# Norm, position biases and the first operand split in one block between two networks

### What does this kernel compute?

```python
def first_block(...):
    ...                                   # mixers and PEER layers
    return rmsnorm(hl, norm_f_g)

def rms_norm(x, g):
    xf = x.astype(jnp.float32)
    y = xf * lax.rsqrt(jnp.mean(xf * xf, axis=-1, keepdims=True) + NORM_EPS)
    return (y * g.astype(jnp.float32)).astype(x.dtype)

def head_bias(table, dist):
    return jnp.moveaxis(table[rel_bucket(dist)].astype(jnp.float32), -1, 0)

def second_block(...):
    h = x
    for i in range(DEPTH):
        h = h + 0.5 * swiglu(rms_norm(h, norm_g[i, 0]), ffn1_wi[i], ffn1_wo[i])
        ...                               # attentions with head_bias, branches
        lam = jnp.exp(jnp.sum(lp[0] * lp[1])) - jnp.exp(jnp.sum(lp[2] * lp[3])) + lam_init
        ...
    return rms_norm(h, final_norm)
```

### Which lines change?

The norm's block and the split's block go; what they did is recorded in the bias block, on the same engines' queues. The squares are made by two operations of 128x1024 rather than eight of 128x256, and summed to one chunk by VectorE, so the sum over features takes one product rather than eight. ScalarE makes the squares, copies the bias line, takes the root and the exponential, makes the high parts and then copies the ten turned pairs. VectorE adds the squares, fills `cmp_bias`, makes the sums for lambda, inverts the root, scales `h`, makes the low parts and ends with the copies into `cmp_bias`. `Split.scalar` waits for the scaled chunk; `high_of` and `scale_split` are gone.

```diff
@@ Split
         act.wait_ge(self.ready, c + 1)
-        self.high_of(act, k)
-
-    def high_of(self, act, k):
         if self.gain is not None:
...
-def scale_split(nc, name, h, pair, gain):
-
-    with stage(nc, name) as S:
-        split = Split(lambda c: h[:, c, 0:T], pair[0], pair[1], gain)
...
@@ bias_stage
-def bias_stage(nc, bias, cmp_bias, neg_lam, cols, dram):
+def bias_stage(nc, bias, cmp_bias, neg_lam, cols, dram, h, ones, gain_f, split):
...
+        stats = Statistics(h, ones, S.sb("rstd", [P, T]))
+        stats.open(S, S.ps("total", [P, 512]))
+        scaled = S.sem("scaled")
+        split.open(S, scaled)
         block = S.block()
...
             pe.matmul(line_acc[:, :], table[:, :], onehot[:, :], start=True, stop=True).then_inc(lined, 1)
+            stats.sum(pe)
             pe.wait_ge(exchange_in, 16)
...
         def _(act):
+            stats.square(act)
             act.wait_ge(lined, 1)
             act.activation(line[:, :], line_acc[:, :], ACT.Copy).then_inc(line_out, 1)
+            stats.root(act)
             act.wait_ge(dotted, 1)
             act.activation(dots[:, :, :], dots[:, :, :], ACT.Exp).then_inc(exped, 1)
+            act.wait_ge(cols_loaded, 16)
+            for c in range(KD):
+                split.scalar(act, c)
             for n in range(pairs):
...
         def _(dve):
             chain = Chain(dve, ordered)
+            stats.add(dve)
             chain(dve.memset(cmp_bias[:, :, :, :], NEG))
...
             dve.tensor_reduce(dots[:, :, :], prod[:, :, :, :], X_AXIS, ALU.add).then_inc(dotted, 1)
+            stats.invert(dve)
+            for c in range(KD):
+                dve.scalar_tensor_tensor(out=h[:, c, 0:T], in0=h[:, c, 0:T], scalar=gain_f(c), in1=stats.rstd[:, :],
+                                         op0=ALU.mult, op1=ALU.mult).then_inc(scaled, 1)
+            for c in range(KD):
+                split.vector(dve, c)
             dve.wait_ge(exped, 1)
...
@@ build
-    norm(nc, "norm_f", lambda c: h[:, c, 0:T], lambda c: h[:, c, 0:T], KD, T, ones, lambda c, s: cols[:, at + c:at + c + 1])
-    dump("h_first", h)
...
-            bias_stage(nc, bias, cmp_bias, neg_lam, cols2, dram)
...
-            scale_split(nc, "first_split", h, x_in, lambda c: cols2[:, at_in + c:at_in + c + 1])
+            bias_stage(nc, bias, cmp_bias, neg_lam, cols2, dram, h, ones, lambda c: cols[:, at + c:at + c + 1],
+                       Split(lambda c: h[:, c, 0:T], x_in[0], x_in[1], lambda c: cols2[:, at_in + c:at_in + c + 1]))
```

### What did one profiled run look like?

How to read it: one execution, slowest core, us unless ns; L and a number is a source line. 1 busy time by engine, 2 the same in 40 slices (tenths; PEclk the granted TensorE clock), 3 DMA queues, 4 the chain that set the end, 5 groups by cost and what they waited for, 6 DMA issues and landing times. The chain is left out here.

```text
span 4684.2 us, 74402 instructions
## 1 busy us (share of the span) xinstructions
PE 4087.9 (87%) x28286; PEld 3883.9 (83%) x28286; DVE 3273.8 (70%) x5799; ACT 2026.7 (43%) x3493; POOL 1150.1 (25%) x1007
## 2 busy tenths in 40 slices
PE   6777988879899997848999999699898989989798
PEld 4655887879899996738999999599787989978798
DVE  5865699668688886466987688566575676657566
ACT  4142333657533333324544444344463444446344
POOL 0000000657688883010049545100000000000000
PEclk8888998999999998978999999899898999989899
DMA  6403354998899994405876788455324545532453
GB/s 223 146 32 126 100 163 133 300 288 289 280 328 334 332 333 171 168 9 184 253 244 218 236 298 300 154 182 167 113 78 142 184 154 180 168 107 84 140 185 126
DMA packets 304585, 896.19 MB, mean 191 GB/s; under 512 B 62128, under 2 KB 97936, under 8 KB 303334
## 3 DMA queue, kind: packets, MB, share of 16 engines
q1 hardware_dynamic: 215094, 673.80, 42.7%
q0 software_dynamic: 55520, 201.60, 12.8%
q10 hardware_dynamic: 33616, 16.02, 1.3%
HBM read 834.92 MB, written 56.14 MB: 190 GB/s over the span
## 5 line engine op out<-in xcount | busy, mean ns | idle before, releaser
L153 DVE TENSOR_TENSOR weight_lo<-weight_ring,weight_hi 128x1024 fp32r<-128x1024 f32 x1084 | 1354.5, 1250 | 873.1 <-ACT weight_hi L148 856.4
L148 ACT ACTIVATE weight_hi<-weight_ring 128x1024 fp32r<-128x1024 f32 x1084 | 1141.7, 1054 | 1330.4 <-issue 683.6
L185 PE MATMUL pair0e_acc<-pair_xh,weight_hi 128*128 128x384 f32 (+1 forms) x1152 | 411.8, 357 | 21.5 <-ACT pair0e_gelu L2336 18.9
L185 PE MATMUL pair0e_acc<-pair_xl,weight_hi 128*128 128x384 f32 (+1 forms) x1152 | 400.2, 347 | 0.0
L185 PE MATMUL pair0e_acc<-pair_xh,weight_lo 128*128 128x384 f32 (+1 forms) x1152 | 399.6, 347 | 0.0
L185 PE MATMUL pair0e_acc<-pair0e_coef_hi,weight_hi 128*128 128x384 f32 x1024 | 343.2, 335 | 16.3 <-DVE pair0e_coef_lo L2067 16.3
L185 PE MATMUL pair0e_acc<-pair0e_coef_lo,weight_hi 128*128 128x384 f32 x1024 | 342.8, 335 | 0.0
L185 PE MATMUL pair0e_acc<-pair0e_coef_hi,weight_lo 128*128 128x384 f32 x1024 | 342.8, 335 | 0.0
L185 PE MATMUL peer10e_dot<-peer_xh,weight_hi 128*128 128x224 f32 (+1 forms) x1152 | 324.9, 282 | 8.3 <-DVE weight_lo L153 5.9
L185 PE MATMUL peer10e_dot<-peer_xl,weight_hi 128*128 128x224 f32 (+1 forms) x1152 | 318.0, 276 | 0.0
L185 PE MATMUL peer10e_dot<-peer_xh,weight_lo 128*128 128x224 f32 (+1 forms) x1152 | 318.0, 276 | 0.0
(11 more groups left out here) (617 smaller groups left out, 12376.2 us busy)
## 6 DMA issues: line engine op xcount, KB each, us to landing
weight_ring<-in_w_tiles SPq DMA_DIRECT2D x572, 512.0 KB
weight_ring<-in_peer_tiles SPq DMA_DIRECT2D x512, 512.0 KB
pair_acts<-pair0e_gelu SPq DMA_DIRECT2D x64, 384.0 KB
pair0e_act_in<-pair_acts SPq DMA_DIRECT2D x64, 384.0 KB
peer_acts<-peer10e_gelu SPq DMA_DIRECT2D x64, 224.0 KB
peer10e_act_in<-peer_acts SPq DMA_DIRECT2D x64, 224.0 KB
pair_coefs<-pair0e_G ACTq DMA_DIRECT2D x8, 1536.0 KB
pair0e_kept_in<-pair_coefs SPq DMA_DIRECT2D x64, 192.0 KB
```

What stands on the lines that cost most here:

```text
L148: act.activation(self.tile_of(self.hi, g), self.ring[:, g % RING, :], ACT.Copy).then_inc(self.hi_done, 2)
L153: dve.tensor_tensor(self.tile_of(self.lo, g), self.ring[:, g % RING, :], self.tile_of(self.hi, g).bitcast(F32), ALU.subtract).then_inc(sel ...
L185: last = pe.matmul(out, lhsT, rhs, start=start and i == 0, stop=stop and i == len(passes) - 1, **more)
```

### How long did it take before?

| | before |
|---|---|
| median of 3 runs | 4701.01 us |
| lowest, highest | 4680.74, 4704.79 us |
| the profiled execution, its own time | 4686.01 us |
| its span | 4684.2 us |
| PE (TensorE) busy | 4087.9 us, 87% |
| DVE (VectorE) busy | 3273.8 us, 70% |
| ACT (ScalarE) busy | 2026.7 us, 43% |
| 2985 to 2992 us: PE / DVE / ACT busy | 0.84 / 4.80 / 1.31 us |
| 2992 to 3036 us: PE / DVE / ACT busy | 18.23 / 8.78 / 10.99 us |
| granted TensorE clock there, and in 3036 to 3060 us | 0.66; 0.86 |
| first ffn_gu products, 3041.65 to 3045.91: each; start to start | 0.41 us; 0.21 us |
| ffn_gu products from 3046.12 on: each; start to start | 0.28 us; 0.12 us |
| bias block: line product starts; its copy; store issued; reload issued | 3007.46; 3009.39; 3010.00; 3011.51 us |

### Did it help?

The changed kernel took 4672.44 us (median of 4 runs, 4668.93 to 4676.64) beside 4697.84 us for the kernel before (median of 4, 4680.74 to 4704.79). The medians lie 25.4 us apart. The forecast was 4678 us, within 4660 to 4692.

The account below looks back on a forecast made before the run. No engine is full; a serial chain of short steps bounds the stretch between the networks. 12.9 us of earlier start and 4.56 of split make 17.5, with 1 to 2 of clock 19 us; forecast 4678 us, range 4660 to 4692.

Parts of the forecast that it names:

- The norm leaves the path: Bias block: the first table load is issued near 2990.5 us instead of 3003.40, norm running beside the chain; 12.9 us less.
- The split leaves it: Behind the bias chain, before the first ffn_gu product: the split's 4.56 us (3036.03 to 3040.59) drop out.
- Norm and split end before the bias lines are back from DRAM: Bias block: norm and split finish near 3008.5 us, some 2 us before the lines return near 3010.4.
- The clock: First feed-forward products: if shorter PE idle keeps the clock up, 22 save 0.09 us each; 1 to 2 us taken.
- Later stages don't take the gain back: After the changed code: later stages' waits for weights would take back the rest; with delayed swaps and high scatter, near 4703 us.
- The sum, 19 us: Whole kernel: 17.5 us from the earlier chain and dropped split, plus 1 to 2 us of clock; 19 us, 0.4%.
- The absolute time, 4678 us: Whole kernel: likeliest time 4678 us, the median of 4701 being high in a 24 us scatter around 4695.
- The forecast's strongest way to miss: Norm and split queued on ScalarE and VectorE delay ten swaps, later stages wait for weights, scatter falls high: near 4703 us.

### Why was the prediction right?

The main cause: the position biases are made by a chain that reads nothing of `h` (load tables, one product, store, reload, ten products), about 33 us long, and in the kernel before it stood behind the norm and ahead of the split, each in a block of its own. In one block it starts 0.87 us after the last residual update instead of 13.60 us. With the same block and the same operations but the norm recorded first, the stretch from the last update to the next network's first product was 45.47 us instead of 34.54 us: the overlap itself, not the number of blocks, carries 10.9 of the 17 us. Most of the rest is the split, 4.4 us; the shorter form of the norm and its saved block are worth 1.0 to 1.5 us where the norm is on the path (12.63 us with the norm first, against 13.60 and 14.13 us with it in its own block), and nothing where it is hidden.

- **The norm leaves the path, 12.9 us forecast.** The interval between the last residual update and the first table load fell by 12.73 us, from 13.60 to 0.87 us. With the norm alone back in its own block the stretch was 48.13 us, 13.6 us longer than in the changed kernel.
- **The split leaves it, 4.56 us forecast.** Measured 4.44 us (5.27 to 0.83 us between the last `cmp_bias` copy and the first product). With the split alone back in its own block it was 5.33 us again.
- **Norm and split end before the bias lines are back from DRAM, by an estimated 2 us.** They ended 2.9 us before the first of the ten products that turn the lines. ScalarE and VectorE were queued with both jobs and delayed nothing.
- **The clock, 1 to 2 us forecast for a shorter idle ahead of the feed-forward.** Right in kind, somewhat more in size: 2.17 us. The products went from 0.21 to 0.12 us apart, the two levels of 1.2 and 2.4 GHz; the granted clock in 3026 to 3050 us was 1.00. Eight useless products in the split's block of the kernel before gave the same 2.17 us, so it is the clock. The products followed 0.12 us apart from the start after 0.81, 1.82 and 1.86 us of idle, and 0.21 us apart after 6.30 and 6.39 us. But the full 2.17 us can't be counted on: with the norm recorded first, also after 1.86 us of idle, the products fell to 0.21 us apart after ten of them, and 1.5 of the 2.17 us were lost. The Trainium skill ("TensorE: Matmul & The Clock Gate", Part 1: The HAM clock gate) says that the slow level is the default and that activity releases it. The trace of the kernel before agrees: after the idle the products ran 0.21 us apart up to 3045.91 and 0.12 us apart from 3046.12 on.
- **Later stages don't take the gain back: shown for the first 196 us only.** From the first feed-forward product to the first product of the next projection (`in_cols`) it was 198.1 us before and 196.0 us after, and 195.9 us with the useless products: the 2.1 us are still there. To the end of the program they can't be followed. From the first feed-forward product to the end it was 1642.9 us before and 1643.7 us after, and 1641.7 to 1646.2 us over all six traces, so a later loss of this size is neither shown nor ruled out.
- **The sum, 19 us.** The traces give 16.96 + 2.17 = 19.1 us, the whole 21 us with an interval of 12 to 29 us. Beside the median of the 20 later runs of the kernel before, 4691.25 us, the changed kernel is 18.8 us faster.
- **The absolute time, 4678 us.** It was 4672.44 us, 5.6 us lower. The mis-sized step was the drop expected from the median known at the time, 4701.01 us: 23 us were allowed, 19 for the change and, by subtraction, 4 for that median's place in its scatter, and 28.6 us came. That the median was high was right in kind: 20 more runs of the kernel before had one of 4691.25 us.
- **The forecast's strongest way to miss**, that the merged queues of ScalarE and VectorE delay the ten turning products, was not seen: these took 11.55 us after and 11.63 us before, and the first of them waited for the reload alone.

Less sure is the whole of the kernel with the norm alone put back: it took 1.0 times the time of before (0.999 to 1.0009), where its trace leaves 5.6 us of gain. The norm's place in the stretch is shown by the trace; why that kernel's whole shows no gain is open.

### What carries over to other kernels?

Between two stages that fill the chip, look for a chain of loads and short steps that doesn't read what the last stage made, and start it beside the steps that end that stage. Here the norm and the split were the shorter part and vanished behind the chain; the order in each engine's queue decided it, more than the number of blocks. Check in the trace that the shared engines end their other job before the chain's longest DMA is back. A stretch of 17 us in 4700 is read from the trace between two fixed events: 20 runs of one kernel spread over 15.6 us (4684.51 to 4700.06).

### What did the runs show of the hardware that was not expected?

The time ahead of the changed code varied between profiled runs by 18.5 us, about as much as the change is worth: the last residual update ended between 2987.15 us (one block, norm first) and 3005.64 us (split back). A part of it lies in the first network's odd layer. The views of 2020 to 2060 us (columns as above), first of the kernel after, then with the norm back, with the split back, and with the useless products:

```profile
2020.00:2060.00 40.00, 26.55 (x117) 16.62 (x115) 23.42 (x64) 11.41 (x24) 6.18 (x8) 0.81 0.00 0
```

```profile
2020.00:2060.00 40.00, 33.14 (x104) 20.78 (x104) 20.11 (x56) 9.42 (x19) 5.54 (x8) 0.50 0.00 1
```

```profile
2020.00:2060.00 40.00, 29.00 (x86) 16.98 (x84) 20.54 (x56) 9.37 (x18) 6.05 (x8) 0.50 0.00 1
```

```profile
2020.00:2060.00 40.00, 33.13 (x104) 20.45 (x100) 20.11 (x56) 10.01 (x20) 5.71 (x8) 0.50 0.00 0
```

The granted clock is 0.50 throughout in three runs, 0.81 in this one and 0.85 and 0.74 in the other two, in code that comes earlier than anything changed. From the first product of this part to the first of the layer's output projection it was 106.4 us in the changed kernel and 110.9 us with the norm back. Whether that is chance or follows from the kernel isn't shown by one trace of each; but the mean clock of a whole run varied as far between the ten runs of the kernel with the norm back (0.932 to 0.939) as between the six profiled runs (0.932 to 0.938).

A short idle doesn't guarantee the high clock either. With the norm first in one block, TensorE idled the same 1.86 us ahead of the feed-forward as in the kernel after; its products started 0.12 us apart, fell to 0.21 us apart after ten of them, though they followed each other without a gap, came back to 0.12 us from 3037.43 on, and the row-sum product was at 7.29 us instead of 5.77.
